# Reordering VectorE's folds, sums and remainders in the gated-MLP tiles, and one ScalarE pair at the end of each half

## The edit

In VectorE's loop body the steps of a tile stand in another order. The sum s1 of the next tile goes ahead of take_second; take_third and take_gate_second go behind the s4 remainder, the sum s2, the first remainder of the next tile and y_rest; take_up_first and take_gate_first go behind the sum s3, with the fourth remainder and the sum s4 of the next tile ahead of take_gate_first, which is now the last step. On ScalarE, in the last tile of each half, gelu(t) stands ahead of the first rounding of w_down. No operation is added or taken away.

```diff
--- before.py
+++ after.py
@@ -1194,8 +1194,8 @@
                             take_gate_rows(t)
                             tap(t)
                         if last:
+                            gelu(t)
                             down_round(0, h, 0)
-                            gelu(t)
                         else:
                             block_round(t + 1, ahead[2])
                             block_round(t + 1, ahead[3])
@@ -1825,39 +1825,41 @@
                         if not direct:
                             block_rest(t, "a12")
                             block_rest(t, "a22")
-                            take_second(t)
-                            take_third(t)
-                            take_gate_second(t)
-                            block_rest(t, "s4")
                         if folds_next:
                             block_sum(t + 1, "s1")
                         if first:
                             frame_rest("t1")
+                        if not direct:
+                            take_second(t)
+                            block_rest(t, "s4")
+                        if folds_next:
+                            block_sum(t + 1, "s2")
                         if not last:
                             block_rest(t + 1, ahead[0])
-                        if folds_next:
-                            block_sum(t + 1, "s2")
                         if first:
                             frame_rest("t3")
                         if inner:
                             y_rest(t - 1)
+                        if not direct:
+                            take_third(t)
+                            take_gate_second(t)
                         if not last:
                             block_rest(t + 1, ahead[1])
                             if first:
                                 frame_rest("t2")
                             block_rest(t + 1, ahead[2])
-                        if not direct:
-                            take_up_first(t)
                         if folds_next:
                             block_sum(t + 1, "s3")
                         if first:
                             frame_rest("t4")
                         if not direct:
-                            take_gate_first(t)
+                            take_up_first(t)
+                        if not last:
+                            block_rest(t + 1, ahead[3])
                         if folds_next:
                             block_sum(t + 1, "s4")
-                        if not last:
-                            block_rest(t + 1, ahead[3])
+                        if not direct:
+                            take_gate_first(t)
                         if last:
                             convolve(t)
                             down_rest(0, h, 0)
```

## What the kernel has to compute

```python
def conv_ffn(h, prev, w_gate, w_up, conv_w, conv_b, w_down):
    g = h @ w_gate
    u = h @ w_up
    l = g.shape[1]
    gp = jnp.concatenate([prev.astype(g.dtype), g], axis=1)
    gc = conv_b
    for i in range(CONV_W):
        gc = gc + conv_w[i] * gp[:, i:i + l]
    y = (jax.nn.gelu(gc) * u) @ w_down
    return y, gp[:, -(CONV_W - 1):]
```

## The kernel as it stood

| | |
|---|---|
| time, median of 3 runs | 1543.1 us (1541.38 to 1544.84) |
| profiled execution, its own time | 1544.84 us |
| span of the profiled execution | 1543.3 us |
| PE busy | 1524.0 us (99%) |
| DVE busy | 947.8 us (61%) |
| ACT busy | 601.3 us (39%) |
| POOL busy | 399.3 us (26%) |
| granted TensorE clock, mean | 0.994 |
| DMA | 162.53 MB, mean 105 GB/s |

### Its profile

One profiled execution on the slowest core, in us unless ns is written; L12 is line 12 of the kernel. 1 busy time (PEld: TensorE's weight loads), 2 busy tenths in 40 slices (PEclk: granted clock), 3 DMA queues, 4 the chain that ended last, 5 costly groups with the idle time before them and its releaser, 6 DMA issues.

```text
span 1543.3 us, 26459 instructions
## 1 busy us (share of the span) xinstructions
PE 1524.0 (99%) x10474; PEld 1449.9 (94%) x10474; DVE 947.8 (61%) x1474; ACT 601.3 (39%) x1100; POOL 399.3 (26%) x437
## 2 busy tenths in 40 slices
PE   9999999999999999999999999999999999999998
PEld 6899878999999999999988998799999999999997
DVE  3323778579893279873422247766898823898523
ACT  4332267236452135542222323652454511454412
POOL 3270020444331002222306401204442210132222
PEclk9999999999999999999999999999999999999998
DMA  5321254223243224212223212522333332332222
GB/s 206 123 72 61 86 199 153 62 78 144 106 143 99 72 82 153 94 60 86 86 95 116 83 55 102 202 109 86 110 110 124 117 110 74 107 140 83 63 75 87
DMA packets 44454, 162.53 MB, mean 105 GB/s; under 512 B 5792, under 2 KB 8256, under 8 KB 43264
## 3 DMA queue, kind: packets, MB, share of 16 engines
q1 hardware_dynamic: 39680, 129.70, 25.3%
q0 software_dynamic: 2464, 28.26, 4.8%
q10 hardware_dynamic: 2208, 3.15, 0.6%
HBM read 149.08 MB, written 30.88 MB: 117 GB/s over the span
## 4 chain that ended last, share of the span: by engine, by line
PE 89%; DVE 6%; issue 2%; ACT 1%; DMA 1%; POOL 0%; POOLq 0%; ACTq 0%; SPq 0%; DVEq 0%
PE PSUM L2319 31%; PE PSUM L1956 30%; PE PSUM L2006 14%; PE PSUM L2031 7%; PE PSUM L1932 5%; DVE XN L1667 1%; PE PSUM L2179 1%; PE PSUM L2184 1%; DVE RS L1257 1%; PE PSUM L2022 1%; DMA CAK<-ca_kt 0%; DVE WL L1252 0%; ACT PS L948 0%; DVE XNL L1627 0%; DVE CT L1714 0%
## 5 line engine op out<-in xcount | busy, mean ns | idle before, releaser
L1252 DVE TENSOR_TENSOR WL<-RAW,WH 128x1024 fp32r<-128x1024 f32 (+2 forms) x140 | 174.1, 1245 | 339.3 <-ACT WH L877 339.2
L877 ACT ACTIVATE WH<-RAW 128x1024 fp32r<-128x1024 f32 (+2 forms) x140 | 129.2, 924 | 478.2 <-PE PSUM L1956 313.5
L2319 PE MATMUL PSUM<-XNH,WH 128*128 128x320 f32 x544 | 168.1, 309 | 0.5 <-DVE WL L1662 0.5
L2319 PE MATMUL PSUM<-XNL,WH 128*128 128x320 f32 x544 | 167.7, 308 | 0.0
L2319 PE MATMUL PSUM<-XNH,WL 128*128 128x320 f32 x544 | 167.6, 308 | 0.0
L1956 PE MATMUL PSUM<-XNH,WH 128*128 128x320 f32 x560 | 128.8, 311 | 1.0 <-DVE XNL L1627 1.0
L1956 PE MATMUL PSUM<-XNL,WH 128*128 128x320 f32 x560 | 127.2, 308 | 0.0
L1956 PE MATMUL PSUM<-XNH,WL 128*128 128x320 f32 x560 | 127.2, 308 | 0.0
L1956 PE MATMUL PSUM<-YH,WL 128*128 128x320 f32 x544 | 123.6, 308 | 0.0
L1956 PE MATMUL PSUM<-YH,WH 128*128 128x320 f32 x544 | 123.6, 308 | 0.0
L1956 PE MATMUL PSUM<-YL,WH 128*128 128x320 f32 x544 | 123.6, 308 | 0.0
(11 more groups left out here) (298 smaller groups left out, 3828.1 us busy)
## 6 DMA issues: line engine op xcount, KB each, us to landing
RAW<-w_gu SPq DMA_DIRECT2D x88, 512.0 KB, 4.1
RAW<-w_in SPq DMA_DIRECT2D x40, 512.0 KB, 3.6
RAW<-w_down SPq DMA_DIRECT2D x32, 384.0 KB, 3.0
RAW<-w_down SPq DMA_DIRECT2D x32, 320.0 KB, 2.8
CAK<-ca_kt SPq DMA_DIRECT2D x16, 512.0 KB, 4.9
CAV<-ca_v SPq DMA_DIRECT2D x16, 512.0 KB, 4.5
RAW<-w_out SPq DMA_DIRECT2D x16, 512.0 KB, 3.6
ca_kt_copy<-ca_kt POOLq DMA_DIRECT2D x16, 512.0 KB, 5.1
```

Of the source, the lines that this page charges most:

```text
L877: nc.scalar.activation(WH[:, s, 0:width], RAW[:, s, 0:width], ACT.Copy).then_inc(hi_ready[s], 1)
L1252: nc.vector.tensor_tensor(WL[:, s, 0:width], RAW[:, s, 0:width], WH[:, s, 0:width].bitcast(F32), ALU.subtract).then_inc(lo_ready[s], 1)
L2319: last = nc.tensor.matmul(out, w[:, P * k:P * (k + 1)], x, start=start and k == 0 and p == 0, stop=stop and k == KT // 2 - 1 and p == 2)
```

## On the chip

The kernel now needs 2.5% more time.

| | before | after |
|---|---|---|
| time, median | 1542.6 us (1541.38 to 1544.84, 4 runs) | 1580.9 us (1579.8 to 1583.04, 4 runs) |
| span of the profiled execution | 1543.3 us | 1576.9 us |
| granted TensorE clock, mean | 0.994 | 0.992 |
| DVE busy | 947.8 us | 981.3 us |

The ratio is 1.0249, with a 95% interval of 1.0235 to 1.0262: the kernel became 38 us slower.

The account below looks back on a forecast made before the run. The prediction took TensorE to bound the feed-forward stage, with VectorE's gains and new waits absorbed by slack: path sum 0 us, perhaps 0.5 us off. It forecast 1543.0 us, 8 times in 10 between 1541.0 and 1545.2 us.

Parts of the forecast that it names:

- TensorE is at its limit and the change can win next to nothing: Feed-forward stage: TensorE waits for nothing, 948 matmuls at 146.8 ns each; its instructions stay unchanged, path sum 0 us.
- Moving work ahead of the third fold fills about 2.4 us of idle time at the head of a stretch: Third fold of tile 11: VectorE stands 3.03 us before it; sums and remainders put ahead fill some 2.4 us.
- The moved s1 sum costs 0.6 us wherever it stands: VectorE work put ahead of the third fold, the s1 sum included: about 0.6 us for each piece.
- The late gate fold makes VectorE stand 0.5 us per tile, and an iteration becomes 13.1 us: Before the convolution VectorE waits about 0.5 us per tile for the tap; iteration from some 12.5 to about 13.1 us.
- Slack of about 1 us is left at the end of a stretch: a12 remainder of tile 15: slack 0.3 + 2.4 us less three or four times 0.5, still about 1 us.
- The GELU ahead of the first w_down rounding still leaves 0.5 us: End of a half: rounding goes behind a 0.83 us GELU; its remainder ends some 0.5 us before TensorE asks.
- The strongest way to slower, 1548 us: Late a12 remainders stall TensorE 0.4 us in two tiles of six stretches, 4.8 us; slower by over 0.2%: chance 0.08.

## Looking back

### Why the prediction was wrong

The main cause: the kernel became 38 us slower because VectorE was made slower per tile in two independent ways and then set TensorE's pace. An iteration of its loop, one folded tile, lasted 12.53 us before, already 0.2 us more than the 84 matmuls x 0.1467 = 12.32 us of TensorE for the tile; VectorE's lead at the head of a stretch of folded tiles paid for that. After the change it lasted 14.85 us, and the lead was soon spent. Of the 2.3 us, 1.1 us come from the s1 sum, which now runs at the same time as GpSimd's product of UT and CT and is held until that product ends (1.78 us against 0.69). The rest comes from moving the gate fold to the end (waits of 0.60 us for the tap, the first step of the convolution on ScalarE, and 0.30 us for the s3 rounding, and small gaps between a remainder and the sum that waits for it). With the s1 move alone the kernel took 1556.6 us, with the gate move alone 1569.8 us, against 1541.6 us for the kernel before on that chip. With the gate move taken out of the change it took 1546.6 us, and with GpSimd's product cut to 16 of the 256 columns of each half, which removes the collision and leaves the rest of the product out, 1551.3 us.

- **TensorE is at its limit and the change can win next to nothing.** Right: 146.7 to 146.8 ns per matmul in the feed-forward stretch and beside it, and no run was faster than the kernel before. It does not follow that there is little to lose: by the prediction's own sum the tightest remainder came 0.3 us ahead of its need.
- **Moving work ahead of the third fold fills about 2.4 us of idle time at the head of a stretch.** Right. Before, VectorE stood in front of the third fold for 18.2 us in 6 places; with the fold late, for 0.7 us in 2. Between two kernels that both have the early s1 sum, the one with the late third fold (and the new ScalarE order) took 1546.6 us and the other 1556.6 us. A part that the prediction did not name: the s4 remainder no longer stands behind that fold, and with the s1 move alone it was this remainder that TensorE waited for longest.
- **The moved s1 sum costs 0.6 us wherever it stands.** This step failed, and it was the first of the two that mattered. The sum has both operands in SBUF, and its new place is 1.2 us behind the convolution (two remainders), just where GELU ends and GpSimd's product begins. It took 1.78 us there. The Trainium skill, page "SBUF — State Buffer", section "Who interferes with whom", says that a VectorE instruction with two SBUF inputs contends with a GpSimd instruction that reads SBUF, and that one with at most one SBUF input, outside the 2-port perf modes, does not. The trace agrees on both: the sum waits, while the fold of one PSUM and one SBUF operand takes 0.48 us beside the second product, as without it. The evidence was in the trace of the kernel before, in two rows that the prediction did not put side by side:

```profile
474.64 1.39 DVE L1252 TENSOR_TENSOR WL<-RAW,WH 128x640 fp32r<-128x640 f32 x1 [3.04 <-ACT WH L877]
```

```profile
474.06 1.29 POOL L835 TENSOR_TENSOR YT<-UT,CT 128x512 f32<-128x512 f32 x1 [6.29 <-ACT UT L1135]
475.30 1.02 POOL L840 TENSOR_TENSOR YT<-UT,CT 128x128 f32<-128x128 f32 x1
```

  A subtraction that takes 0.83 us elsewhere (at 483.79, for example) took 1.39 under the product, and the small product 1.02 instead of 0.43.
- **The late gate fold makes VectorE stand 0.5 us per tile, and an iteration becomes 13.1 us.** The mechanism was right and the size too small. The wait for the tap measured 0.60 us. The prediction left out that the same move puts the s3 remainder only one fold behind the s3 sum, so ScalarE's rounding is not ready (0.30 us), and puts that sum right behind the remainder that it waits for. Alone, this move made the iteration 13.81 us, 1.28 us more than before, not 0.6.
- **Slack of about 1 us is left at the end of a stretch.** Wrong as a result of both. With 1.28 us per tile in place of 0.5 the slack is gone even without the collision: the kernel with GpSimd's product cut lost 9.7 us. With the collision on top, each iteration lags TensorE by 14.85 - 12.32 = 2.5 us.
- **The GELU ahead of the first w_down rounding still leaves 0.5 us.** Wrong once VectorE comes late. With the gate move taken out of the change, the down projection waited for its first remainder at all four heads, 2.3 us in the list of waits (0.6 us at the longest), about half of the 5.0 us by which that kernel is slower than the kernel before. In the changed kernel it waited 2.4 us at two of the four heads. The three kernels with the old ScalarE order show no such wait. With GpSimd's product cut the 0.5 us held: the remainder ended at 474.32 and the down projection began at 474.83. The prediction took the last convolution to be as early as before. Its last VectorE step started 3.9 us ahead of the down projection in the kernel before and 4.0 us with the product cut, but only 2.8 us ahead of the time at which the down projection was due (474.0 us) with the gate move taken out. No run changed this pair alone.
- **The strongest way to slower, 1548 us.** The named mechanism, late a12 remainders in the last tiles of each stretch, is the one that happened, though not for the reason given (a filled wait that gives back less): the trace of the changed kernel lists 27 waits for block remainders, the longest, up to 1.8 us, at block a12. It was priced at 0.4 us in two tiles per stretch, where one 2.3 us addition recurs in every tile once the slack is spent.

The losses do not add: 15.0 us for the s1 move alone and 28.2 us for the gate move alone, less the 10.0 us by which the late third fold and the ScalarE pair together made the kernel faster, make 33 us, and 38 us were measured. Each loss counts only beyond a slack that they share. This fits what taking one out of the changed kernel recovers: 34 us without the gate move, which costs 28.2 us alone, and 30 us without the collision, where the s1 move costs 15.0 us alone.

### What to carry to other kernels

When a second engine's loop is within a few per cent of the bottleneck's, price a reordering on that engine by its new period per tile, not by the waits it removes once: here the loop was already 2% longer than TensorE's work (12.53 us against 12.32 us, the excess paid from slack), and 1.1 us more per tile, on its own, cost 15.0 us. Before moving an instruction, list what runs on the other engines in its new slot, and what it waits for there; here an instruction with both operands in SBUF lost 1.1 us under a GpSimd operation that reads SBUF, and folds with one operand in PSUM lost nothing there. Put something between a producer and the step that needs another engine's answer to it. Where a step is moved to the very edge of its slack, ask whether that slack still stands when another part of the same change makes an engine late.

### What the runs showed of the hardware

A wait between VectorE and GpSimd for SBUF does not appear as idle time. It is inside the duration of the instruction (1.78 us in place of 0.69, with no releaser named), so it shows only as a duration that varies for one shape. The two engines took turns: the sum that came second waited for the end of the first product, 591.47 us, and finished 0.56 us later; GpSimd's second product, which came third, took 0.89 instead of 0.43 us. With the product of 1.33 us cut to 0.30 us, the sum took 0.74 us. The kernel before shows the same wait on GpSimd's side: its copies of GP to TAIL at 577.89 and 578.32 us, under VectorE's sums and remainders, took 0.48 and 0.67 us, and those of the kernel after at 586.45 and 586.57 us, beside a fold that reads PSUM and idle time of VectorE, 0.18 and 0.20 us.
